# Expert output scaled by its slot's gate on the way out of PSUM, and scattered by a 0/1 matrix in two passes

## What was changed

The sum of the gate matrix along its columns gives each slot's gate, a column of 128 values (a slot holds one token, so a row has at most one entry that is not 0). ScalarE multiplies the expert's output by it when it makes YEH, and VectorE when it makes YEL. The scatter matrix becomes 1 where the gate is above 0 and 0 elsewhere, so it has no low part, and the scatter has two matmuls in place of three for each of its eight groups of features. `passes` is the helper of three matmuls (high x high, high x low, low x high).

```diff
-        GSH, GSL = sb("GSH", [P, NT], F32R), sb("GSL", [P, NT], F32R)
+        GSH, gates_out = sb("GSH", [P, NT], F32R), sb("gates_out", [P, NT])
+        slot_gate = sb("slot_gate", [P, 1])
...
# ScalarE
                     if d == 3:
                         act.wait_ge(sem("gate_turned"), act.snap(r + 1))
-                        a.copy(GSH[:, :], ps[:, 7, 0:NT]).then_inc(sem("gsh_ready"), 1)
+                        a.activation(gates_out[:, :], ps[:, 7, 0:NT], ACT.Copy, accum_out=slot_gate[:, :])\
+                            .then_inc(sem("slot_gate_ready"), 1)
...
                     if d == NDE - 1:
                         act.wait_ge(used, at(act, expert_tile(r, NE)))
-                        a.copy(YEH[:, :], ps[:, 4:6, :].rearrange("p b n -> p (b n)")).then_inc(sem("yeh_ready"), 1)
+                        act.wait_ge(sem("slot_gate_ready"), act.snap(r + 1))
+                        a.activation(YEH[:, :], ps[:, 4:6, :].rearrange("p b n -> p (b n)"), ACT.Copy,
+                                     scale=slot_gate[:, :]).then_inc(sem("yeh_ready"), 1)
...
# VectorE
                     if d == 3:
-                        dve.wait_ge(sem("gsh_ready"), dve.snap(r + 1))
-                        v.tensor_tensor(GSL[:, :], ps[:, 7, 0:NT], GSH[:, :].bitcast(F32), ALU.subtract)\
-                            .then_inc(sem("gs_split"), 1)
+                        dve.wait_ge(sem("slot_gate_ready"), dve.snap(r + 1))
+                        v.tensor_scalar(GSH[:, :], ps[:, 7, 0:NT], 0.0, None, ALU.is_gt).then_inc(sem("gs_made"), 1)
...
                     if d == NDE - 1:
                         dve.wait_ge(sem("yeh_ready"), dve.snap(r + 1))
-                        v.tensor_tensor(YEL[:, :], ps[:, 4:6, :].rearrange("p b n -> p (b n)"),
-                                        YEH[:, :].bitcast(F32), ALU.subtract).then_inc(sem("ye_split"), 1)
+                        v.scalar_tensor_tensor(out=YEL[:, :], in0=ps[:, 4:6, :].rearrange("p b n -> p (b n)"),
+                                               scalar=slot_gate[:, :], in1=YEH[:, :].bitcast(F32),
+                                               op0=ALU.mult, op1=ALU.subtract).then_inc(sem("ye_split"), 1)
...
# TensorE, scatter
-                    pe.wait_ge(sem("gs_split"), pe.snap(r + 1))
+                    pe.wait_ge(sem("gs_made"), pe.snap(r + 1))
...
                 for c in range(4 * i, 4 * i + 4):
-                    mm = passes(ps[:, 4 + c % 4, 0:NT], [y[:, c * P:(c + 1) * P] for y in (YEH, YEL)],
-                                (GSH[:, :], GSL[:, :]), True, True)
+                    for y in (YEH, YEL):
+                        mm = t_.matmul(ps[:, 4 + c % 4, 0:NT], y[:, c * P:(c + 1) * P], GSH[:, :],
+                                       start=(y is YEH), stop=(y is YEL))
```

## What the kernel has to compute

```python
def moe_swiglu(h, w_router, w_gu, w_down):
    logits = jnp.einsum('btd,de->bte', h, w_router, preferred_element_type=jnp.float32)
    top_v, top_i = lax.top_k(logits, TOP_K)
    gates = jax.nn.softmax(top_v, axis=-1)
    comb = jnp.einsum('btk,btke->bte', gates, jax.nn.one_hot(top_i, N_EXPERTS, dtype=jnp.float32))
    out = jnp.zeros(h.shape, jnp.float32)
    for e in range(N_EXPERTS):
        out = out + comb[..., e:e + 1] * swiglu(h, w_gu[e], w_down[e]).astype(jnp.float32)
    return out.astype(h.dtype)
# D_MODEL 1024, D_FF_EXPERT 3584; x = x + moe_swiglu(rmsnorm(x, g), ...)
```

## Where the time went without the edit

| | before |
|---|---|
| median of 3 runs | 1753.37 us (1750.53 to 1756.7) |
| the profiled execution's own time | 1749.23 us |
| its span | 1747.5 us |
| mean granted TensorE clock | 0.926 |
| TensorE busy | 1631.0 us (93%) |
| VectorE busy | 1278.8 us (73%) |
| ScalarE busy | 943.1 us (54%) |
| DMA | 422.25 MB, mean 242 GB/s |
| chain that ended last, by engine | PE 90%, DVE 5%, ACT 2%, issue 2% |

### Profiler output for the unedited kernel

How to read it: one execution, slowest core, us unless ns; L and a number is a source line. 1 busy time by engine, 2 the same in 40 slices (tenths; PEclk the granted TensorE clock), 3 DMA queues, 4 the chain that set the end, 5 groups by cost and what they waited for, 6 DMA issues and landing times.

```text
span 1747.5 us, 22663 instructions
## 1 busy us (share of the span) xinstructions
PE 1631.0 (93%) x8522; PEld 1374.0 (79%) x8523; DVE 1278.8 (73%) x1211; ACT 943.1 (54%) x839; POOL 98.6 (6%) x121
## 2 busy tenths in 40 slices
PE   5979878999988987999999999999999999999996
PEld 2469778999978776888888788888788888888884
DVE  7966345566354435688898788888888988898884
ACT  2022034443344423677676677676676776776772
POOL 2660010200010000000000000000000000000000
PEclk8986589999998557999999999999999999999997
DMA  1000065955455002599898799998899998899990
GB/s 64 23 2 1 7 233 169 251 203 183 169 169 199 1 1 97 220 365 371 339 365 317 299 363 369 336 362 318 325 358 361 349 358 324 327 374 353 361 351 27
DMA packets 61648, 422.25 MB, mean 242 GB/s; under 512 B 8142, under 2 KB 8294, under 8 KB 11505
## 3 DMA queue, kind: packets, MB, share of 16 engines
q1 hardware_dynamic: 58496, 411.03, 62.8%
q0 software_dynamic: 3056, 9.85, 2.9%
HBM read 413.97 MB, written 6.88 MB: 241 GB/s over the span
## 4 chain that ended last, share of the span: by engine, by line
PE 90%; DVE 5%; ACT 2%; issue 2%; DMA 0%; SPq 0%; DVEq 0%; ACTq 0%
PE ps L1398 24%; PE ps L1399 24%; PE ps L1400 23%; PE ps L1305 3%; PE ps L1593 1%; PE ps L1606 1%; PE ps L1287 1%; PE ps L1376 1%; PE ps L1377 1%; PE ps L1390 1%; PE ps L1326 1%; PE ps L1351 1%; PE ps L1486 1%; ACT WH L516 1%; PE ps L1513 1%
## 5 line engine op out<-in xcount | busy, mean ns | idle before, releaser
L980 DVE TENSOR_TENSOR WL<-raw,WH 128x2048 fp32r<-128x2048 f32 x387 | 886.1, 2292 | 221.2 <-ACT WH L516 217.9
L516 ACT CAST WH<-raw 128x2048 fp32r<-128x2048 f32 x387 | 739.5, 1912 | 209.3 <-PE ps L1400 205.2
L1398 PE MATMUL ps<-WH,XEH 128*128 128x512 f32 x896 | 361.5, 403 | 8.2 <-DVE WL L980 3.7
L1399 PE MATMUL ps<-WL,XEH 128*128 128x512 f32 x896 | 353.7, 395 | 0.0
L1400 PE MATMUL ps<-WH,XEL 128*128 128x512 f32 x896 | 348.9, 389 | 0.0
L1398 PEld LDWEIGHTS ps<-WH,XEH 128*128 128x128 f32 x896 | 168.7, 188 | 46.1 <-DVE WL L980 3.9
L1400 PEld LDWEIGHTS ps<-WH,XEL 128*128 128x128 f32 x896 | 168.8, 188 | 42.9
L1399 PEld LDWEIGHTS ps<-WL,XEH 128*128 128x128 f32 x896 | 169.1, 189 | 31.9
L1398 PE MATMUL ps<-WH,AFH 128*128 128x512 f32 x448 | 178.9, 399 | 0.0
L1400 PE MATMUL ps<-WH,AFL 128*128 128x512 f32 x448 | 177.6, 397 | 0.0
L1399 PE MATMUL ps<-WL,AFH 128*128 128x512 f32 x448 | 177.5, 396 | 0.0
(11 more groups left out here) (356 smaller groups left out, 2019.2 us busy)
## 6 DMA issues: line engine op xcount, KB each, us to landing
raw<-in_we SPq DMA_DIRECT2D x336, 1024.0 KB, 5.8
raw<-in_wd SPq DMA_DIRECT2D x51, 1024.0 KB, 5.1
bias_rows<-SC POOLq DMA_DIRECT2D x1, 3072.0 KB, 36.1
BIAS<-bias_rows POOLq DMA_DIRECT2D x16, 128.0 KB, 9.6
X<-in_xT SPq DMA_DIRECT2D x1, 1056.0 KB, 5.4
out_yT<-XN SPq DMA_DIRECT2D x2, 528.0 KB, 2.7
out_ks<-KCT POOLq DMA_DIRECT2D x1, 1024.0 KB, 5.0
out_vs<-VC POOLq DMA_DIRECT2D x1, 1024.0 KB, 9.7
```

Of the source, the lines that this page charges most:

```text
L516: a.copy(WH[tile[2] % SPLIT][:, :], raw[slot_][:, :]).then_inc(sem("hi_made"), 1)
L980: v.tensor_tensor(WL[tile[2] % SPLIT][:, :], raw[tile[2] % RING][:, :], hi_, ALU.subtract)\
L1398: t_.matmul(out, sh, mh, start=first, stop=False)
L1399: t_.matmul(out, sh, ml, start=False, stop=False)
```

## On the chip

Run time stayed within half a per cent, down by 0.39%.

| | before | changed |
|---|---|---|
| median of 7 runs each | 1753.37 us (1749.34 to 1757.75) | 1746.96 us (1745.06 to 1748.57) |
| ratio, 95% interval | | 0.9961 (0.9945 to 0.9978) |
| span of the profiled execution | 1747.5 us | 1746.2 us |
| TensorE busy | 1631.0 us | 1626.7 us |

A forecast was written before the change was run, and what follows sets the result against it. TensorE was taken to bound the expert stage; 6.7 us from seven inner experts and 1.4 us after the last make 8.1 us, net gain 7.9 us, for 1745.4 us, between 1741.5 and 1750.

The forecast's parts named there:

- 7 x 8 x 0.12 = 6.7 us: Scatters of the seven inner experts: eight matmuls fewer in each, each giving back 0.12 us, 6.7 us saved.
- follow one another without a gap: Expert stage: TensorE's matmuls run without pause, so TensorE bounds it while ScalarE and VectorE wait for buffers.
- about 125: Expert stage: the time in us that one expert was said to take.
- the sum: Scatter savings of 6.7 us in inner experts and 1.4 us after the last, together 8.1; net gain 7.9 us.
- The end of the last expert: Scatter alone on the chain: 0.5 + 0.9 = 1.4 us saved, less perhaps 0.1 to 0.2 us for scaled operations.
- The scaled operations: YEH copy and YEL subtraction with the gate: length kept within 0.1 us, hidden in the seven inner experts.
- the forecast's rival: Per-partition scalar doubles both PSUM operations, 1.0 and 1.2 us more; time near 1755 us; no chance of its own given.

## Review

### Why the prediction was right in sign, and where its sum was wrong

The kernel went from 1753.37 to 1746.96 us (ratio 0.9961, 0.9945 to 0.9978); forecast was 1745.4 us. The main cause of the gain is the one named: the scatter has 64 matmuls fewer, and each gives back the 0.12 us between two starts and not its 0.28 us of length. With the middle matmul left out and nothing else touched, the kernel took 1749.75 us against 1755.13 (ratio 0.9970, 0.9958 to 0.9983), and an inner expert away from the loop's jump became 0.95 to 0.97 us shorter, for the 0.96 us of eight matmuls.

**The step that failed** is the factor of seven in "7 x 8 x 0.12 = 6.7 us", the saving for the seven experts whose scatter lies between the next expert's products. In two of the seven inner experts the shorter scatter saves nothing. After the first and second turn of TensorE's loop over pairs of experts its sequencer jumps back, which takes 5.6 to 6.4 us (the third time, not taken, 0.083 us). The jump begins about 0.2 us after VectorE's first addition to X, 11.1 to 11.2 us after the YEH copy, however long the scatter is. The matmuls handed over before only cover the front of that wait, and the scatter was among them. So TensorE stood idle there for 3.68 and 3.00 us before, and for 4.67 and 4.46 us after the change. These two experts took 128.84 and 126.67 us before and 129.48 and 128.37 us after. With the loop written out both became 123.41 before and 122.10 after the change, and the seven inner experts together gained 8.6 us in place of 3.6. Five experts at 0.97 us are 4.9 us, 1.9 us under the forecast, before what the two lost. The forecast's ground, that the matmuls "follow one another without a gap", holds for the expert it was read from and for all but the two behind a jump. (An expert took 123.4 to 129.5 us, 127.3 on average and not "about 125", which no term uses.)

What made those two longer, by 0.64 and 1.70 us, and not merely no shorter, is the end of the hole and the clock behind it. These holes in TensorE's work ended 0.03 and 0.50 us later against the YEH copy, and the 48 matmuls from there on took 0.91 and 1.50 us more, since the granted clock stood at 0.50, half of full, for 5.4 us in place of 3.3 after the first hole and for 3.4 us in place of not at all after the second; 0.30 us went off again by the term below. That the shorter scatter brings this clock is not shown. With a single matmul left of the three for each group, so that the first hole was 5.17 us long, the half clock after it lasted 3.2 us; with only four bytes added to the kernel before, the second hole, of 3.08 us, was followed by half clock as well.

The Trainium skill, in "Runtime: NRT & Kernel Launch", section "Instruction fetch mechanics", says that prefetch runs straight on, and that a taken branch whose target lies outside the two buffered pages has to wait for the page by DMA. The trace agrees as far as it goes: the long ones are the taken jumps, and in both kernels three packets of the instruction queue, of 16 KB, start within 9 us of one another, the first of them 3.3 to 4.0 us after the taken jump began, where away from the taken jumps, around the one not taken too, they are 22 to 30 us apart. That the wait is for these packets was not tested by itself.

**A term that was not in the sum** makes up for a part of it. The new buffer for the slot's gate has 4 bytes for each partition and moves the buffers behind it. An unused buffer of four bytes in that place, with nothing else changed, took the time from 1754.75 to 1751.78 us (ratio 0.9980, 0.9966 to 0.9994) and made an inner expert 0.25 to 0.36 us shorter: the down-projection's matmuls start 0.2335 us apart in place of 0.2352. The changed kernel has the same 0.2335. That is why its five undisturbed experts gained 1.10 to 1.31 us and not 0.97; in the three in which TensorE also gathers the next pair's tokens 0.12 us of it is given back, since it waits there 0.29 in place of 0.16 us for a tile of VectorE's (0.20 with the four bytes alone). Over eight experts the moved buffers are worth some 2 to 3 us, an estimate from these rows. The two errors have opposite signs, so the forecast time is closer than its steps were: that is luck.

**The end of the last expert** came near: from the YEH copy to the second addition 7.24 us in place of 8.71, 1.5 us less, where 1.4 less 0.1 to 0.2 had been forecast. That it fits to 0.3 us is in part luck. With the scatter of 24 matmuls and the plain copy this stretch took 8.45, 8.71 and 9.38 us in three kernels, with 16 matmuls 7.16 to 7.24, and with the loop written out in both the gain was 2.15 us; the granted clock falls to half in this stretch, and not at the same matmul in each profile.

**The scaled operations** keep their length within 0.1 us, as forecast: the copy 1.12 us for 1.02 and the subtraction 1.28 for 1.22, hidden in the inner experts: the first product behind the first half of the scatter starts without a wait. So is the forecast's rival refuted that a scalar for each partition makes both twice as long, for a time near 1755 us. A kernel with the scaling and a middle pass of zeros was 4 us slower than before (1759.59 us, ratio 1.0023), but its extra buffer moved the others by another 1056 bytes, its products ran at another pace and the clock fell at other places, so the price of the scaling alone rests on these rows.

**The sum redone** from the two profiles: five experts 5.9 us shorter, two 2.3 us longer, the end 1.5 us shorter, together 5.1 us, which is also what the stretch from the start of the expert stage to the end of the span lost (1045.9 to 1040.8 us). The medians gained 6.4 us with an interval of 3.9 to 9.6, too wide to check the parts, which rest on one profile of each kernel. The profile of the kernel before was the only one of six with the loop whose clock stayed full after the second hole; the other five lost about 1.5 us there.

### What to carry to other kernels

A matmul taken out of a stream is worth the distance between two starts, and only where the engine goes on working: look for the places where its sequencer jumps or waits, since work in front of a fixed wait is free already. Read every turn of a loop in the trace, not one. Where a gap of microseconds names a releaser that had finished long before, look at the engine's own sequencer. When an edit adds or resizes a buffer, time the same kernel with only that shift before crediting the edit with the last tenths of a per cent. And look at the granted clock behind every hole: here it was as much of the time as the hole's own growth.

### What the runs showed of the hardware that was not expected

- A taken jump of TensorE's loop took 5.6 to 6.4 us, twelve taken jumps in six profiles; the one not taken took 0.083 us in each. With TensorE's loop written out and nothing else done the kernel before took 1744.97 us against 1754.75 (ratio 0.9936, 0.9920 to 0.9951), and the changed kernel 1735.26 us (ratio to the kernel before 0.9874, 0.9854 to 0.9894).
- A shift of later buffers by 4 bytes changed the median length of the 512-column matmuls with AFH from 397 to 393 ns, and their starts from 0.2352 to 0.2335 us apart. Which buffer's address does it, and why, stays open.
- Of the twelve holes behind these jumps, 3.00 to 5.17 us of TensorE idle, eleven were followed by a granted clock of 0.50 to 0.72 over the next 3.4 us, and the shortest by 1.00. Each such hole made its expert longer by more than its idle time: 5.4 us for 3.68 before, 7.4 for 4.67 after the change, 3.3 for the shortest. How long the half clock lasted did not go with the length of the hole: 3.3 us after 3.68, 5.4 after 4.67, 3.2 after 5.17.
- ScalarE's copy of 128x1024 from PSUM took 1.02 us plain and 1.12 us with a scale for each partition; reading out its accumulator was an instruction of its own of 0.195 us.
